# Hybrid decoder layer on eight cores: new order of loads, norms, gate, softmax and retention, and all projection work of a sweep step in one place

## The chip, the cores and the metric

One Trainium2 chip, eight NeuronCores, one program on all of them. Each batch row of the four goes to two cores: both compute keys, values and retention state for all positions of the sequence they see, and each computes the output for every other 512-token tile. No core waits for another. The metric is device time in microseconds of the slowest core. Comparisons of two kernels are made on one chip.

## The reference, cut to what matters

One decoder layer, with x of 4 x 4096 x 1024, in three residual steps:

```
h  = rms_norm(x, g_mix);  proj = h @ w_in            # 3584 columns
rq, rk = rotary(...);     ro = chunkwise_retention(rq, rk, rv)
ro = rms_norm(ro, ret_gn_g) * silu(rg)               # 4 heads of 128
sq, sk = rms_norm(...)                               # 8 heads of 64
z = sq.sk / 8;  w = exp(log_sigmoid(z) + sum over later keys of log_sigmoid(-z))
so = w @ sv                                          # strictly causal "stick breaking"
x += concat(ro, so) @ w_out
x += softmax(rms_norm(hx @ w_xq) . rms_norm(m @ w_xk)) @ xv @ w_xo    # 256 memory tokens, 4 heads of 256
x += square(relu(rms_norm(x) @ w_up)) @ w_down       # hidden 4096
```

## The kernel before, in words

A core works on eight tiles of 512 tokens (T = 0 to 7, four blocks of 128 each) and on the memory (called MEMT). The odd tiles are its own, the output is for these; of the even ones it needs keys, values and state only. The program is written for each engine apart, with semaphores by hand. What an engine does is a list of *jobs* (tuples like `('sk', T, g)`), the same list for all engines; `pe_job`, `act_job`, `dve_job`, `pool_job` and `sp_job` each do their engine's part of a job or nothing. So the order of the list is the order on every engine's queue, and an engine never passes a job that it has to wait in.

`projection_mains` and `cross_mains` write a list of *mains*, each with *followers* and their distance in mains; `with_followers` puts them in one row. The jobs by name:

- `fs`, `ft` (with `ofs`/`oft` and `hfs`/`hft` for the two later norms): sum of squares of a block of 128 tokens, scale, transpose. Before, ScalarE squares with an accumulator (L1160) and makes the reciprocal root with Ln and Exp (L1162, L1164), GpSimd multiplies (L676, L727), TensorE transposes (L808), VectorE multiplies by the gain (L1304).
- `sk`, `sq`, `rg`, `rk`, `rq`, `rv`, `sv`: the pieces of the input projection, four groups of eight 512-column matmuls each (L821 and L831). `skn`/`skm`, `sqn`/`sqm`, `ron`/`rom`: head norms. `rgm`: the gate; ScalarE makes the sigmoid out of the bank with three passes (L1182 to L1186) and VectorE multiplies (L1390), and only then is the bank free.
- `qk`, `sc`, `ro`, `kv`: retention; in an own tile they all stand behind the projections.
- `wo`, `xq`, `xst`, `xs`, `xe`, `xn`, `pt`, `xa`, `wx`: output projection and cross-attention. A softmax unit is `xs` (scores of one block and two heads, L971; maximum, L1484), `xe` (Exp out of the bank into the one buffer `PBf`, L1209), `xn` (division, L1495), `pt` (transposes of two units, L981).

The list is cut into six windows. Window 0 is `open` (tiles 0 and 1, all eight PSUM banks). Windows 1 to 4 are `woven`: the list runs inside the sweep over the own tile o = 0, 1, 2, 3, whose 32, 64, 96 and 128 steps take banks 0 to 5, and the jobs share banks 6 and 7. Window 1 holds tiles 2 and 3, window 2 tiles 4 and 5, window 3 the memory and tiles 6 and 7, window 4 the cross-attention of own tiles 2, 0 and 1. Window 5 is `open` again (cross-attention of own tile 3), and then comes the MLP, which runs by itself.

A step t of a sweep takes 128 keys, 512 queries and two heads. TensorE: scores (L1036), carried sum (L1051), the triangle (`within`, L1058), column sums (L1069), values (L1080). ScalarE: three passes over 128 x 1024: Exp (L1225), Ln (L1230), Exp (L1236). VectorE: one copy of the column sums (L1547), which the carried sum of the next step waits for. `share` deals the jobs of the window out over its steps, in proportion to the width of a step, as two portions: 35% between the carried sum and the triangle, 65% at the end. VectorE has the same portions on either side of its copy; ScalarE does the first before its last pass, the second after the Ln of the next step.

Loads: SyncE issues the constants, the token rows (`xl`, L524, L526, L578), the stores of the bf16 weights to a scratch in HBM (L536) and their loads from it (L539, L588). GpSimd issues the casting loads: w_in (L629), and at the head of window 4 w_out, w_xq, xkvd and w_xo (L636 to L641); the first `wo` waits for all three weights on one semaphore, `ow_ld`. In the MLP a chunk of 512 hidden columns is 128 matmuls up (L771), then 128 down (L782), eight times; the down part waits for all squares of its own chunk (L1138).

## Time and profile before

| | |
|---|---|
| median of 3 runs | 2281.89 us (2281.68 to 2468.29) |
| the profiled execution, its own time | 2293.35 us |
| its span on the slowest core (core 4) | 2291.5 us (all cores 2271.5 to 2291.5) |
| PE busy | 1758.6 us, 77% |
| ACT busy | 1291.9 us, 56% |
| DVE busy | 910.0 us, 40% |
| POOL busy | 475.8 us, 21% |

The span is a row of stages, one after the other, and the shares of the whole span mix them: ScalarE is at 9 tenths in some slices and at 3 in others. So each stage is read by itself. A stage ends where VectorE copies the last attention output of a sweep (L1536), at 476.5, 734.7, 1098.2 and 1717.8 us; the first sweep step stands at 254.6 us, the first MLP matmul at 1827.0 us. Matmul records carry a duration of about 379 ns for 512 columns, though they follow each other faster; of TensorE the idle time is more telling than the busy time.

### The profile page before, as it was taken

Reading aid. Unit: us, or ns where it says so; the run is one execution under the profiler, and the core shown is the slowest. Engines: PE = TensorE matmul, PEld = TensorE weight load, DVE = VectorE, ACT = ScalarE, POOL = GpSimd, SP = SyncE. Lnnn points to the kernel's source line nnn. Section 1 sums busy time; section 2 is a strip of 40 time slices with the busy share of each in tenths; the row PEclk is TensorE's granted clock in tenths of the full one; section 3 lists DMA queues with packets and bytes.
Section 4 is the critical chain, followed back from the end, with each engine's and each line's share of the span. In section 5 each row is a group of like instructions: output and inputs, shape, how many; then the busy total and the mean of one; then the engine's idle time right before and its main releaser. Section 6 shows DMA issues by size and latency. Waiting matters only on the chain.

```text
span 2291.5 us, 30157 instructions; the slowest of 8 cores (2271.5 to 2291.5 us)
## 1 busy us (share of the span) xinstructions
PE 1758.6 (77%) x9032; PEld 672.0 (29%) x9032; DVE 910.0 (40%) x1452; ACT 1291.9 (56%) x1828; POOL 475.8 (21%) x399
## 2 busy tenths in 40 slices
PE   0087797778797798798077787688687599999999
PEld 0043232323232222232022222222223244444444
DVE  2045434544345443344133443433443433333333
ACT  1023456568885888898077697587672233333333
POOL 2065242423141222130111021022014200000000
PEclk9998678889997899899588898698798799999999
DMA  9811041302122411110800010020025162222203
GB/s 166 233 42 51 28 109 53 106 38 97 56 54 62 129 37 56 37 38 1 160 25 1 28 65 19 1 85 8 1 71 132 58 166 38 38 37 38 38 15 147
DMA packets 53737, 146.95 MB, mean 64 GB/s; under 512 B 5200, under 2 KB 26704, under 8 KB 46928
## 3 DMA queue, kind: packets, MB, share of 16 engines
q1 hardware_dynamic: 25936, 109.37, 14.2%
q0 software_dynamic: 27648, 35.65, 10.1%
q8 instruction: 82, 1.34, 0.2%
q14 instruction: 71, 0.58, 0.1%
HBM read 147.11 MB, written 32.51 MB: 78 GB/s over the span
## 4 chain that ended last, share of the span: by engine, by line
PE 59%; ACT 12%; issue 9%; DVE 8%; DMA 4%; POOL 4%; another core or an unknown queue 1%; SPq 1%; DVEq 0%; ACTq 0%; POOLq 0%
PE ps L771 10%; PE ps L782 10%; PE ps L831 6%; PE ps L1058 5%; PE ps L821 5%; PE ps L1036 4%; PE ps L1069 3%; PE ps L948 3%; PE ps L1051 2%; ACT s_PR L1160 2%; ACT s_AM L1236 2%; DMA s_PR<-w_xo 2%; PE ps L1080 2%; PE ps L1002 2%; PE ps L937 2%
## 5 line engine op out<-in xcount | busy, mean ns | idle before, releaser
L1547 DVE CAST s_AM<-ps 128x512 bf16<-128x512 f32 (+3 forms) x304 | 197.1, 648 | 472.3 <-PE ps L1069 470.9
L1230 ACT ACTIVATE s_AM<-s_AM 128x1024 bf16<-128x1024 f32 (+2 forms) x320 | 315.3, 985 | 0.4
L1225 ACT ACTIVATE s_AM<-ps 128x1024 f32<-128x1024 f32 (+3 forms) x256 | 241.1, 942 | 112.5 <-PE ps L1036 55.5
L1236 ACT ACTIVATE s_AM<-ps 128x1024 bf16<-128x1024 f32 (+3 forms) x256 | 240.7, 940 | 104.9 <-PE ps L1058 98.8
L1300 DVE TENSOR_TENSOR s_PR<-ps,s_PR 128x512 f32<-128x512 f32 x256 | 176.3, 691 | 285.6 <-PE ps L782 257.8
L782 PE MATMUL ps<-s_AM,s_KV 128*128 128x512 bf16 x1024 | 222.3, 379 | 14.5 <-ACT s_KV L1138 14.5
L1136 ACT ACTIVATE s_PR<-ps 128x512 f32<-128x512 f32 x128 | 76.4, 597 | 269.3 <-PE ps L771 269.0
L771 PE MATMUL ps<-s_KV,s_AM 128*128 128x512 bf16 x1024 | 225.0, 382 | 1.7 <-DVEq L1290 1.7
L1058 PE MATMUL ps<-s_AM,s_negU 128*128 128x512 bf16 (+3 forms) x640 | 200.5, 398 | 0.5 <-ACT s_AM L1230 0.3
L831 PE MATMUL ps<-s_PR 128*128 128x512 bf16 x672 | 185.9, 390 | 14.8 <-DVE s_PR L1402 8.5
L727 POOL TENSOR_SCALAR s_PR<-s_PR,s_st 128x1024 bf16<-128x1024 f32 x32 | 91.0, 2844 | 471.2 <-ACT s_st L1164 471.2
L808 PE MATMUL ps<-s_ident,s_PR 128*128 128x128 bf16 x528 | 53.1, 248 | 174.2 <-POOL s_PR L676 139.4
L1036 PE MATMUL ps<-s_AM,s_KV 64*128 64x512 bf16 (+3 forms) x640 | 128.8, 396 | 75.2 <-ACT s_AM L1236 58.1
L1160 ACT ACTIVATE s_PR<-s_PR 128x1024 bf16<-128x1024 f32 x66 | 69.5, 1053 | 162.6 <-DMA s_PR<-xv 79.5
L821 PE MATMUL ps<-s_PR 128*128 128x512 bf16 x416 | 132.4, 434 | 30.9 <-DVE s_AM L1390 16.9
L683 POOL TENSOR_TENSOR s_PR<-s_PR 128x512 bf16<-128x512 f32 x68 | 76.6, 1127 | 332.5 <-DVE s_PR L1328 308.5
L676 POOL TENSOR_SCALAR s_PR<-s_PR,s_st 128x1024 bf16<-128x1024 f32 x34 | 96.6, 2844 | 234.5 <-ACT s_st L1164 234.5
L782 PEld LDWEIGHTS ps<-s_AM,s_KV 128*128 128x128 bf16 x1024 | 99.6, 98 | 137.2 <-issue 18.2
L771 PEld LDWEIGHTS ps<-s_KV,s_AM 128*128 128x128 bf16 x1024 | 100.8, 98 | 124.6 <-issue 5.6
L1069 PE MATMUL ps<-s_AM,s_gsum 128*64 128x512 bf16 (+3 forms) x608 | 126.8, 414 | 0.0
L1080 PE MATMUL ps<-s_AM,s_KV 128*64 128x512 bf16 (+3 forms) x640 | 126.7, 393 | 0.0
L1304 DVE TENSOR_TENSOR s_PR<-ps,s_gcols 128x1024 bf16<-128x1024 bf16 x62 | 75.7, 1221 | 126.9 <-PE ps L808 126.4
(131 smaller groups left out, 2276.5 us busy)
## 6 DMA issues: line engine op xcount, KB each, us to landing
s_PR<-wscr SPq DMA_DIRECT2D x33, 1024.0 KB, 5.7
s_PR<-xv SPq DMA_DIRECT2D x48, 512.0 KB, 4.4
out<-s_PR SPq DMA_DIRECT2D x32, 512.0 KB, 2.7
s_AM<-w_up POOLq DMA_DIRECT2D x16, 512.0 KB, 7.4
s_AM<-w_down POOLq DMA_DIRECT2D x16, 512.0 KB, 7.0
s_PR<-out SPq DMA_DIRECT2D x16, 512.0 KB, 17.5
s_KV<-w_in POOLq DMA_DIRECT2D x6, 1024.0 KB, 31.6
wscr<-s_KV SPq DMA_DIRECT2D x6, 1024.0 KB, 21.6
```

What stands on the lines that cost most here:

```text
L771: ins = pe.matmul(bank(g % 4), WUc[wb][:, kc, j * 128:(j + 1) * 128], hmT[:, t4, kc, :], start=kc == 0, stop=kc == 7)
L782: ins = pe.matmul(bank(4 + g % 4), uTc[wb][:, j, blk * 128:(blk + 1) * 128], WDc[wb][:, j, nh * 512:(nh + 1) * 512], start=j == 0, stop=j ...
L821: ins = pe.matmul(out, W[:, k, g * 128:(g + 1) * 128], hT[:, k, :], start=k == 0, stop=k == 7)
L831: ins = pe.matmul(out, hT[:, k, blk * 128:(blk + 1) * 128], W[:, k, :], start=k == 0, stop=k == 7)
L1036: ins = pe.matmul(bank(zb)[:, cs], skT(kb // 4)[pl, pr, (kb % 4) * 128:(kb % 4 + 1) * 128], sqT[o % 2][pl, pr, cs], start=True, stop=di < 0)
L1058: ins = pe.matmul(bank(2 * (t % 2) + hh)[:, cs], negU[:], Lb[t % 2][:, hh, cs], start=False, stop=True, skip_group_check=True)
L1069: ins = pe.matmul(bank(5)[64 * hh:64 * hh + 64, cs], gsum[:], Lb[t % 2][:, hh, cs], start=step == 0, stop=True, skip_group_check=True)
L1225: act.activation(out=Ebuf[t % 2][:, :, cs], in_=zwide(t, cs), func=AF.Exp, **kw).then_inc(sm['a_E'], 1)
L1230: act.activation(out=Lb[t % 2][:, :, cs], in_=Ebuf[t % 2][:, :, cs], func=AF.Ln, bias=1.0).then_inc(sm['a_L'], 1)
L1236: act.activation(out=wT[t % 2][:, :, cs], in_=zwide(t, cs), func=AF.Exp, **kw).then_inc(sm['a_w'], 1)
L1300: dve.tensor_tensor(out=ysl, in0=bank(4 + g % 4), in1=ysl, op=ALU.add).then_inc(sm['f_y'], 1)
L1547: dve.tensor_copy(out=CSb[t % 2][:, cs], in_=bank(5)[:, cs]).then_inc(sm['a_cs'], 1)
```

## The change

- **Start.** Positions and frequencies are loaded first, then two blocks of rows, then the other constants. The rotary table's second half (ScalarE's Sin, VectorE's two passes, stores) becomes a job `rt` behind the norms of tile 0; tiles 0 and 1 get their table by VectorE copies instead of a trip through HBM. The stores of the weights become jobs (`ws`) behind `('sv', 0, 0)`.
- **Norm.** A block's norm is three jobs: `fs` (VectorE, squares with accumulator), `fr` (ScalarE, Ln and Exp of one column), `fh` (VectorE, scale), ahead of `ft`. GpSimd has no part in it.
- **Gate.** VectorE copies the bank of `rg` to `SG` at once; ScalarE makes the sigmoid out of `SG` (`rgs`), VectorE multiplies there (`rgm`).
- **Retention.** Pieces run in the order rk, rq, rv, rg, sk, sq, sv; from rg on one projection group and one retention job take turns.
- **Softmax.** `xs` copies the bank to one of two `PBf` buffers and takes the maximum, which frees the bank; ScalarE works in place there. `pt` is one unit instead of two. The units of heads 0 and 1 lie among the second half of `xq`, those of heads 2 and 3 among `pt` and `xa`.
- **Weights of the output.** w_out is loaded behind `('sq', 7, 3)`, w_xq and w_xo behind `('sv', 7, 3)`, each with its own semaphore.
- **Sweep.** `values(t - 1)` stands ahead of `within(t)`, and `share` deals 0% and 100%: all jobs of a step stand behind its column sums.
- **MLP.** Up of chunk c + 1 stands ahead of down of chunk c.

The places that the prediction speaks of, in the order in which instructions stand:

SyncE's queue, from the loads of the first rows on, before (`s_PR<-xv` are rows of x; `wscr` is the weights' scratch, `rotd` the rotary table's):

```order
L524 DMA s_PR<-xv 128x1024
L526 DMA s_PR<-xv 128x1024
L528 DMA rotd<-s_AM 128x2048
L530 DMA rotd<-s_AM 128x2048
L533 DMA s_PR<-rotd 128x2x256 x2
L536 DMA wscr<-s_KV 128x4096 x4
L536 DMA wscr<-s_PR 128x4096
L536 DMA wscr<-s_KV 128x4096 x2
L539 DMA s_PR<-wscr 128x4096 x2
L578 DMA s_PR<-xv 128x1024 x4
```

and of the change:

```order
L599 DMA s_PR<-xv 128x1024 x4
L606 DMA rotd<-s_AM 128x2048
L608 DMA rotd<-s_AM 128x2048
L613 DMA s_PR<-rotd 128x2x256
L603 DMA wscr<-s_KV 128x4096 x6
L603 DMA wscr<-s_PR 128x4096
L599 DMA s_PR<-xv 128x1024 x4
L613 DMA s_PR<-rotd 128x2x256
L622 DMA s_PR<-wscr 128x4096 x3
```

With the two of L557, which stand ahead of the constants, six row loads instead of two are now issued ahead of the seven stores to `wscr`; those of the last two blocks of tile 1 (in the second x4) still stand behind them.

TensorE in window 4, one step of the sweep in the query projection (`s_KV` in L1036 is the keys, `s_negO` the carried sum, `s_negU` the triangle, `s_gsum` the column sums; L948 is the projection), before:

```order
L1036 MATMUL ps<-s_AM,s_KV 128x512 x2
L1051 MATMUL ps<-s_AM,s_negO 128x512 x2
L948 MATMUL ps<-s_PR 128x512 x2
L1058 MATMUL ps<-s_AM,s_negU 128x512 x2
L1069 MATMUL ps<-s_AM,s_gsum 64x512 x2
L1080 MATMUL ps<-s_AM,s_KV 64x512 x2
L948 MATMUL ps<-s_PR 128x512 x4
```

and of the change (L1077 scores, L1092 carried sum, L1121 values, L1099 triangle, L1110 column sums, L988 and L1011 the cross-attention's matmuls, L997 its sums of squares):

```order
L1077 MATMUL ps<-s_AM,s_KV 128x512 x2
L1092 MATMUL ps<-s_AM,s_negO 128x512 x2
L1121 MATMUL ps<-s_AM,s_KV 64x512 x2
L1099 MATMUL ps<-s_AM,s_negU 128x512 x2
L1110 MATMUL ps<-s_AM,s_gsum 64x512 x2
L988 MATMUL ps<-s_PR 128x512 x5
L997 MATMUL ps<-s_onec,s_AM 128x1 x8
L1011 MATMUL ps<-s_PR 128x256
```

The two matmuls that stood between carried sum and triangle are gone from there, the values have moved up in front of the triangle, and the whole portion stands behind the column sums.

VectorE in window 4, two softmax units (`s_AM` and `s_PR` as source of the division are the buffer `PBf`), before:

```order
L1484 TENSOR_REDUCE s_st<-ps 128x2
L1486 SCALAR_TENSOR_TENSOR s_st<-s_st 128x2
L1502 COPY s_PR<-ps 128x8x128
L1492 RECIPROCAL s_st<-s_st 128x2
L1495 TENSOR_TENSOR s_PR<-s_AM,s_st 128x512
L1484 TENSOR_REDUCE s_st<-ps 128x2
L1486 SCALAR_TENSOR_TENSOR s_st<-s_st 128x2
L1492 RECIPROCAL s_st<-s_st 128x2
L1495 TENSOR_TENSOR s_PR<-s_AM,s_st 128x512
```

and of the change:

```order
L1548 COPY s_PR<-ps 128x512
L1549 TENSOR_REDUCE s_st<-ps 128x2
L1554 SCALAR_TENSOR_TENSOR s_st<-s_st 128x2
L1560 RECIPROCAL s_st<-s_st 128x2
L1563 TENSOR_TENSOR s_PR<-s_AM,s_st 128x512
L1570 COPY s_PR<-ps 128x4x128
L1548 COPY s_AM<-ps 128x512
L1549 TENSOR_REDUCE s_st<-ps 128x2
L1554 SCALAR_TENSOR_TENSOR s_st<-s_st 128x2
L1560 RECIPROCAL s_st<-s_st 128x2
L1563 TENSOR_TENSOR s_PR<-s_PR,s_st 128x512
L1570 COPY s_PR<-ps 128x4x128
```

A unit now has a copy out of PSUM ahead of its maximum, the transposes' copy comes once a unit, and the divisions take turns between two buffers.

The diff, cut to its core:

```diff
+def front_chain(m, at, nxt):
+
+    put = []
+    i0, i1, i2, i3 = at
+    put += [(i0 - 2, ('fs', nxt, 0)), (i0 - 1, ('fr', nxt, 0)), (i0, ('fh', nxt, 0)), (i1, ('ft', nxt, 0))]
+    put += [(i0 - 1, ('fs', nxt, 1)), (i0, ('fr', nxt, 1)), (i1, ('fh', nxt, 1)), (i2, ('ft', nxt, 1))]
+    if nxt != MEMT:
+        put += [(i1, ('fs', nxt, 2)), (i2, ('fr', nxt, 2)), (i3, ('fh', nxt, 2)), (i3 + 1, ('ft', nxt, 2))]
+        put += [(i2, ('fs', nxt, 3)), (i3, ('fr', nxt, 3)), (i3 + 1, ('fh', nxt, 3)), (i3 + 2, ('ft', nxt, 3))]
+    for i, key in put:
+        a = min(i, len(m) - 1)
+        m[a][1].append((i - a, key))
...
+    proj['rg'] = [(('rg', T, h), [(2, ('rgs', T, h)), (4, ('rgm', T, h))]) for h in range(4)]
...
+        ret = []
         for h in range(4):
+            ret += [(('sc', T, h, k), []) for k in range(3)]
             if h:
+                ret.append((('ro', T, h - 1), [(3, ('ron', T, h - 1)), (5, ('rom', T, h - 1))]))
+        ret.append((('kv', T), []))
+        ret.append((('ro', T, 3), [(3, ('ron', T, 3)), (5, ('rom', T, 3))]))
+        m = proj['rk'] + proj['rq'] + proj['rv']
+        late = proj['rg'] + proj['sk'] + proj['sq'] + proj['sv']
+        for i, x in enumerate(late):
+            m.append(x)
+            m.append(ret[i])
+        m.append(ret[16])
+    elif T == 0:
+        m = proj['sk'] + proj['rk'] + proj['rv'] + proj['sv'] + [(('kv', T), [])]
     else:
+        m = proj['rk'] + proj['rv'] + proj['sk'][:2] + [(('kv', T), [])] + proj['sk'][2:] + proj['sv']
+    if nxt is not None:
+        front_chain(m, [i for i, (k, _) in enumerate(m) if k[0] == 'sv'], nxt)
...
+        d = ((0, 1, 2, 3), (0, 1, 2, 3), (0, 1, 1, 2), (0, 0, 0, 0))[b]
+        m.append((('wo', o, b, 1), [(x, (k, o, b)) for x, k in zip(d, ('ofs', 'ofr', 'ofh', 'oft'))]))
+    xq = [(('xq', o, d), [(1 if d == 3 else 2, ('xst', o, d // 2))] if d % 2 else []) for d in range(8)]
+    xs = [[(('xs', o, b, hp), [(1, ('xe', o, b, hp)), (2, ('xn', o, b, hp))]) for b in range(4)] for hp in range(2)]
+    pt = [[(('pt', o, b, hp), []) for b in range(4)] for hp in range(2)]
+    xa = [(('xa', o, d), []) for d in range(8)]
+    m += xq[:4]
     for b in range(4):
+        m += [xq[4 + b], xs[0][b]]
+    for b in range(4):
+        m += [pt[0][b], xs[1][b]]
+    for b in range(4):
+        m += [xa[b], pt[1][b]]
+    m += xa[4:]
     for b in range(4):
         m.append((('wx', o, b, 0), []))
...
+            if k == ('sv', 0, 0):
+                res += [('ws', p) for p in ('sk', 'rk', 'rv', 'sv', 'rq', 'rg', 'sq')]
...
+            if k == LAST_RING:
+                res.append(('ow', 0))
+            if k == ('sv', 7, 3):
+                res.append(('ow', 1))
...
-        for frac in (0.35, 0.65):
+        for frac in (0.0, 1.0):
...
+        sp.dma_start(out=posi, in_=posd).then_inc(sm['const_ld'], 16)
+        sp.dma_start(out=invf, in_=invfd).then_inc(sm['const_ld'], 16)
+        for b in range(2):
+            sp.dma_start(out=XT[b][:], in_=x_rows(0, b)).then_inc(sm['x_ld%d' % b], 16)
...
+        mlp_pe_up(pe, 0)
         for c in range(8):
+            if c < 7:
+                mlp_pe_up(pe, c + 1)
+            mlp_pe_down(pe, c)
...
             tail(t)
+            if t > lo:
+                values(t - 1)
             some(n1)
             within(t)
             column_sums(t)
-            if t > lo:
-                values(t - 1)
             some(n2)
         values(hi - 1)
 
...
-            act.activation(out=dst, in_=src, func=AF.Square, accum_out=st[:, s0:s0 + 1]).then_inc(ss, 1)
+                f = 8 * O_RANK[T] + (4 if kind == 'hfr' else 0) + key[2]
+                s0, ss, rs, hb = 8 + 4 * (f % 2), sm['h_ss'], sm['h_rs'], sm['h_hb']
             act.wait_ge(ss, f + 1)
+            if f >= 2:
+                act.wait_ge(hb, f - 1)
...
+        elif kind == 'rgs':
+            rg = ('rg',) + key[1:]
+            n = SIG_N[rg]
+            freed(act, rg)
             if n >= 1:
-                freed(act, SIG_BY[n - 1])
-            k = me.inc(act.activation(out=SIGB, in_=bank(b), func=AF.Exp, scale=-1.0))
+                act.wait_ge(sm['sg_done'], n)
+            x = SG[(T // 2) % 2][:, key[2], :]
+            k = me.inc(act.activation(out=SIGB, in_=x, func=AF.Exp, scale=-1.0))
...
-                ins = act.activation(out=PBf[:, h, :], in_=bank(b)[:, h * 256:(h + 1) * 256], func=AF.Exp, scale=st[:, c:c + 1],
-                                     bias=st[:, 66 + h:67 + h], accum_out=st[:, 68 + h:69 + h])
-            ins.then_inc(sm['free%d' % b], 1)
+                ins = act.activation(out=PBf[n % 2][:, h, :], in_=PBf[n % 2][:, h, :], func=AF.Exp, scale=st[:, c:c + 1],
+                                     bias=st[:, s0 + 2 + h:s0 + 3 + h], accum_out=st[:, s0 + 4 + h:s0 + 5 + h])
+            ins.then_inc(sm['x_p'], 1)
...
+        elif kind in ('fs', 'fh'):
+            f = FRONT[('fs',) + key[1:]]
+            s0 = 4 * (f % 2)
+            if kind == 'fs':
+                dve.wait_ge(sm['x_ld%d' % (f % 2)], 16 * (f // 2 + 1))
+                if f >= 2:
+                    full(dve, FT_BY[f - 2])
+                dve.scalar_tensor_tensor(out=HB[f % 2], in0=XT[f % 2], scalar=1.0, in1=XT[f % 2], op0=ALU.mult, op1=ALU.mult,
+                                         accum_out=st[:, s0:s0 + 1]).then_inc(sm['f_ss'], 1)
+            else:
+                dve.wait_ge(sm['f_rs'], f + 1)
+                dve.tensor_scalar(out=HB[f % 2], in0=XT[f % 2], scalar1=st[:, s0 + 2:s0 + 3], scalar2=None,
+                                  op0=ALU.mult).then_inc(sm['f_hb'], 1)
...
+            dve.tensor_copy(out=SG[o % 2][:, h, :], in_=bank(b)).then_inc(free, 1)
...
+            if n >= 2:
+                dve.wait_ge(sm['x_pb'], n - 1)
+            dve.tensor_copy(out=PBf[n % 2], in_=bank(b).rearrange("p (h m) -> p h m", h=2))
+            dve.tensor_reduce(out=st[:, s0:s0 + 2], in_=bank(b).rearrange("p (h m) -> p h m", h=2), axis=AX.X,
+                              op=ALU.max).then_inc(free, 1)
+            freed(dve, key)
```

## Rows read from the trace of the kernel before

**Rows 1.** Stages: stretch, length, busy PE PEld DVE ACT POOL, clock, DMA share, GB/s.

```profile
0.00:254.50 254.50, 112.71 (x564) 54.88 (x564) 96.22 (x146) 51.20 (x96) 94.84 (x88) 0.91 0.49 113
254.50:476.50 222.00, 178.22 (x868) 63.59 (x868) 96.20 (x163) 119.59 (x172) 76.23 (x68) 0.80 0.24 74
476.50:734.70 258.20, 216.98 (x1172) 71.88 (x1172) 115.28 (x195) 208.07 (x260) 73.22 (x69) 0.92 0.23 64
734.70:1098.20 363.50, 299.88 (x1612) 99.91 (x1612) 150.68 (x246) 303.54 (x372) 80.42 (x73) 0.90 0.15 50
1098.20:1150.00 51.80, 3.02 (x16) 1.20 (x16) 0.97 (x3) 2.15 (x5) 3.83 (x5) 0.50 0.96 183
1150.00:1717.80 567.80, 434.54 (x2386) 146.95 (x2384) 225.97 (x367) 426.52 (x596) 92.86 (x48) 0.86 0.09 30
1717.80:1827.00 109.20, 67.09 (x369) 33.23 (x370) 48.35 (x82) 23.83 (x72) 35.44 (x22) 0.78 0.37 92
1827.00:2291.50 464.50, 446.14 (x2048) 200.32 (x2048) 176.32 (x256) 157.03 (x256) 18.94 (x26) 0.99 0.28 66
```

**Rows 2.** Timeline, start and length in us, engine, line, idle before and releaser.

```profile
31.98 0.33 SPq L526 DMA_DIRECT2D s_PR<-xv  x1
...
65.19 22.84 SPq L536 DMA_DIRECT2D wscr<-s_KV  x2
...
92.78 19.24 SPq L578 DMA_DIRECT2D s_PR<-xv  x4
104.05 1.06 ACT L1160 ACTIVATE s_PR<-s_PR 128x1024 bf16<-128x1024 f32 x1 [59.68 <-DMA s_PR<-xv]
...
114.26 2.29 PE L821 MATMUL ps<-s_PR,s_KV 128*128 128x512 bf16 x5 [1.48 <-DVE s_PR L1304]
...
155.37 5.00 PE L821 MATMUL ps<-s_PR,s_KV 128*128 128x512 bf16 x12 [1.48 <-DVE s_PR L1304]
```

**Rows 3.** Groups by line: count, busy us, mean ns, idle before and releaser.

```profile
L1230 ACT ACTIVATE s_AM<-s_AM 128x1024 bf16<-128x1024 f32 (+2 forms) x320 | 315.3, 985 | 0.4
L1236 ACT ACTIVATE s_AM<-ps 128x1024 bf16<-128x1024 f32 (+3 forms) x256 | 240.7, 940 | 104.9 <-PE ps L1058 98.8
...
L1160 ACT ACTIVATE s_PR<-s_PR 128x1024 bf16<-128x1024 f32 x66 | 69.5, 1053 | 162.6 <-DMA s_PR<-xv 79.5 <-PE ps L808 33.3 <-DVE s_st L1518 27.6
L1160 ACT ACTIVATION_READ_ACCUMULATOR s_PR<-s_PR 128x1 f32 x66 | 12.5, 189 | 0.0
L676 POOL TENSOR_SCALAR s_PR<-s_PR,s_st 128x1024 bf16<-128x1024 f32 x34 | 96.6, 2844 | 234.5 <-ACT s_st L1164 234.5
...
L1484 DVE TENSOR_REDUCE s_st<-ps 128x2 f32<-128x512 f32 x32 | 22.1, 691 | 58.1 <-PE ps L971 32.7 <-ACT s_AM L1209 25.4
L1273 DVE SCALAR_TENSOR_TENSOR s_AM<-s_AM 128x2048 f32<-128x2048 f32 x1 | 2.3, 2292 | 0.1
L1271 DVE TENSOR_SCALAR s_AM<-s_AM 128x2048 f32<-128x2048 f32 x1 | 1.2, 1227 | 0.1
```

**Rows 4.** Waits of PE in window 4: us, times, longest.

```profile
PE ps L971 <- ACT s_AM L1209: 38.8, 15, 3.8
...
PE ps L808 <- POOL s_PR L727: 21.8, 4, 5.9
PE ps L981 <- DVE s_PR L1495: 12.5, 3, 4.2
```

**Rows 5.** Waits of ACT in window 4.

```profile
ACT s_AM L1225 <- PE ps L1036: 44.9, 24, 4.9
ACT s_AM L1209 <- DVE s_PR L1495: 33.4, 21, 3.5
ACT s_AM L1236 <- PE ps L1058: 31.7, 27, 5.0
```

**Rows 6.** Timeline at the head of window 4.

```profile
1148.24 0.59 PE L937 MATMUL ps<-s_PR,s_AM 128*128 128x512 bf16 x1 [48.02 <-DMA s_PR<-w_xo]
```

**Rows 7.** Groups by line: the down matmuls of the MLP.

```profile
L782 PE MATMUL ps<-s_AM,s_KV 128*128 128x512 bf16 x1024 | 222.3, 379 | 14.5 <-ACT s_KV L1138 14.5
```

376 lines of the change are left out of this document (176 added, 200 removed).

## The prediction

> **What bounds the kernel now.** I read the stages first [rows 1]: they follow each other, so the time is their sum, and each has its own limit. Window 0 (254.5 us) holds little work: PE starts its first projection at 114.26 [rows 2]. Window 1 (222.0 us for 32 steps) has ScalarE busy for 119.6 and PE for 178.2 at a granted clock of 0.80: PE with its waits. In windows 2 and 3 ScalarE is busy for 208.1 of 258.2 and 303.5 of 363.5 us, so it is idle for 50 and 60; it is the limit, and PE keeps it waiting. Then 51.8 us in which nearly nothing runs. Window 4 has ScalarE busy for 426.5 of 567.8, idle for 141. Window 5 takes 109.2 us with no engine busy above 62%. The MLP is PE end to end: 2048 matmuls in 464.5.
>
> Next the waits of window 4, since it is the longest. PE waits for the softmax: 38.8 us until ScalarE's Exp gives a bank back, 12.5 until the division is done, 21.8 for GpSimd's scale [rows 4]. ScalarE waits 33.4 us until the division frees the only `PBf`, and 44.9 and 31.7 for scores and triangle from a PE that stands in those other waits [rows 5].
>
> **The change, part by part.** The sum is made against the profiled execution (2293.35 us; its span is 2291.5), which lies 11.5 us or 0.5% above the median of the runs shown.
>
> *Start, -64.* Now the third and fourth blocks of rows are issued on SP's queue behind stores that themselves wait for weights (22.84 us for the last two), at 92.78, and land at 104.05 [rows 2]. In the change they go out with the scales of the first two. The rows of blocks 0 and 1 come with the constants; I add 3 us for their bytes, so the angle passes end at 35 instead of 32. VectorE's square of 128x1024 is half of L1273's 2048 columns, 1.15 us; its scale half of L1271, 0.61 [rows 3]. With 11 us for a row load (92.78 to 104.05) and 5 us of norm on either side of it I reach the first projection at 56 (35 + 5 + 11 + 5). `rt` then holds VectorE for some 6 us (ScalarE's two Sin and a table load, then 2.3 + 1.2 and four small copies), while PE fills the eight banks. Tile 0 took 41 us from 114.26 to 155.37 with a load wait in it; without, 34, so to 90. But the last two blocks of tile 1 are still behind the weight stores, whose last now ends at 88.0 (65.19 + 22.84): landed at about 99, through the norm by 103. Tile 1 took 99 us from 155.37 to 254.5. Its VectorE gets four gate copies (0.69, as L1484) and four blocks of square and scale, 10 us more; its retention no longer stands alone at the end, 20 us less at most. I take 87: window 0 ends at 190. Bounds: -45 if tile 1 stays at 99 and starts 7 later, -85 if it takes 70.
>
> *Norm.* ScalarE loses 66 times 1.053 + 0.189 = 1.24 us [rows 3]: 6 times in window 2, 8 in window 3, 24 in window 4. GpSimd loses 66 times 2.84, which lies in front of the transposes. VectorE gets 66 times 1.76, 116 us in all; it is busy for 40% or less of windows 4 and 3, so there it hides. Without that cover it would be the rival below.
>
> *Window 1, -27.* PE's idle time is 222.0 - 178.2 = 44 us. The gate held a bank for three ScalarE passes and GpSimd's scale held the transposes; both go. The chain after the last retention head stays. I take half, 20, and 7 for the clock, which fell in such gaps. Bounds 0 and -45.
>
> *Windows 2 and 3, -27 and -33.* ScalarE's work becomes 208.1 - 7.5 = 200.6 and 303.5 - 9.9 = 293.6. The idle 50 and 60 shrink to 30 and 36, as PE's waits for GpSimd, gate and the retention's row of short jobs halve: 231 and 330. Bounds: idle unchanged (-8, -10), idle of 12 and 15 (-45, -55).
>
> *Load stop, -46.* PE waited 48.02 us for w_xo [rows 6] because one semaphore covers three weights issued after the window. Now w_out is issued nine steps ahead of the end; the other two are needed 12 and more steps later. Left are some 5 us: the rows of x for `wo` are still issued at the barrier, beside two large loads. Bounds -40 and -50.
>
> *Window 4, -114.* ScalarE's work: 426.5 - 24 x 1.24 = 396.7. Of its idle 141 us, 33.4 go with the second `PBf`; the rest mirrors PE's waits of 73 us [rows 4], of which the bank's 38.8 go (VectorE frees it in two passes of 0.69) and about half of the others. I keep 57 idle: 454. Bounds -50 (idle 120) and -140 (idle 31).
>
> *All jobs behind the column sums, values ahead of the triangle: 0.* In a step ScalarE has three passes of about 0.95 [rows 3], 2.85 us. From the end of Ln to its need of the scores after next these 2.85 are free, and triangle, sums, scores take some 1.1, which leaves room for 8 matmuls at 0.216 (464.5 less 14.5 and a few us at either end, over 2048). Window 4 has six a step. The values fill PE's wait for Ln, as two of the jobs' matmuls did. So I cost it at nothing, bounds -20 and, as a rival, a loss.
>
> *Window 5, -19.* Norm chains at its two ends lose GpSimd's 2.84 and ScalarE's 1.24 for 1.76 (2.3 us each, 5 together), and the softmax row, now with xq and xa among it, loses 14. Bounds -5, -30.
>
> *MLP, -14.5.* The eight waits for the squares of the own chunk, 14.5 us [rows 7], are covered by the next up part. The buffers' loads keep a whole part's time. Bounds -12, -15.
>
> Sum: 64 + 27 + 27 + 33 + 46 + 114 + 19 + 14.5 = 344.5; 2293.35 - 344.5 = 1949, and 0.5% less is **1940** for the median.
>
> *The clock, 0.* The mean granted clock is 0.80 in window 1 and 0.99 in the MLP [rows 1], where PE is densest and does the same on all eight cores. I leave each stage at its clock; held at 0.81 in all that is dense, the sum would be 1949 + 145 (worked out with the rivals). The Trainium skill (TensorE: Matmul & The Clock Gate, part 1, on the peak-current limiter) speaks against a change that packs PE: when several cores of a die are dense at once, the die is held at 13/16 of its clock. By that rule the time would be the clock rival's; the MLP's row disagrees with it, window 1's agrees.
>
> **Rivals.**
> *ScalarE stays as idle as it is* (10%): its idle comes from the sweep's own hand-overs, not from the jobs. Then windows 2, 3, 4 keep the shares busy of 0.806, 0.835, 0.751: 249, 352, 528 us, 96 more than forecast: 2045 in the profile, **2035**. For it: 44.9 + 31.7 of the waits are for scores and triangle [rows 5]. Against: they come together with PE's 73.
> *VectorE paces* (8%): a softmax unit costs it three passes of 0.69, one of half that and two small ones (I put 0.3 for both), 2.7 us; eight units are 22, and in the same ten steps ten copies of sums and twelve casts of xq and xa are 15 more: 37 us against 35 for ten of ScalarE's steps (454 over 128, times ten). If each unit also waits for its Exp in order, 20 us per tile (60) and 30 in windows 0 and 1: **2030**.
> *The clock is held at 0.81 where PE is dense* (5%): the MLP's 450 become 555, windows 0 and 1 gain 20 us less each: 145 more, 2094, **2084**.
> *Slower than before* (3%): the jobs in one place hold the scores after next. The 35% moved are two matmuls, 0.43 us a step, 0.87 at the clock's lower level of 1.2 GHz. If the room of 8 matmuls is not there, 288 steps of windows 2 to 4 lose 0.65 on average, 187 us, and block what else was won in them; start (-45), stop (-40) and MLP (-12) remain: 2293 - 97 + 187 = 2383, **2371**. It decides from 0.5 us a step on (97 and the 2%, 46, over 288); the granted clock of 0.86 to 0.92 in these windows says that such steps are rare.
> *It does not do what it says* (2%): the row loads still behind the stores, or w_out late because GpSimd's queue is; then start and stop gain 40 less and windows 1 to 4 a third: **2055**.
>
> **How the numbers follow.** Forecast 72%: 1940, its own range 1865 to 2020. The range goes up to **2060**, which takes in the first, second and last rival; what is left out is the clock, the slower case and the far ends of the forecast. What measurement can tell is about 2%, 45 us: slower 0.03 (that rival), within 2% 0.02 (the edges of the last rival and of the first), faster 0.95 (all else).
>
> **What would show it.** First projection near 55 us and first sweep step near 190; window 1 near 195; ScalarE's idle near 30, 36 and 57 us in windows 2, 3, 4; under 10 us between the third and fourth sweep; no wait of PE above 4 us in the softmax; up and down parts of 27.7 us without gap. It would be wrong if the copies of column sums in VectorE start late and PE waits for them at the carried sum, or if scores come late by more than before.

## The result and the profile after

The changed kernel takes **2093.01 us** (median of 4 runs, 2089.79 to 2096.8) against 2290.71 us for the kernel before in the same comparison: ratio **0.915, 95% interval 0.9095 to 0.9204**. The 2290.71 us are the median of four executions, one of which (2468.29 us) was in a slower state that comes with either kernel, and the ratio goes by the three others. Run again on another chip the changed kernel took 2095.58 us, ratio 0.9177 (0.916 to 0.9193). The forecast was 1940 with a range of 1865 to 2060: the direction was right, the gain was 200 us (profiled executions, 2293.35 to 2093.8) where 345 were forecast, and the time lies above the range.

The profiled execution (slowest core 1, span 2092.0 us) by the same seven stages as [rows 1], the load stop now inside window 4. Columns: stretch, length, busy time of PE, PEld, DVE, ACT, POOL (with counts), granted clock, DMA share, GB/s.

```profile
0.00:207.80 207.80, 110.06 (x564) 53.40 (x564) 125.07 (x190) 38.95 (x73) 61.41 (x76) 0.90 0.58 136
207.80:411.30 203.50, 162.30 (x868) 61.72 (x868) 114.44 (x192) 109.09 (x156) 52.80 (x60) 0.94 0.24 81
411.30:669.60 258.30, 217.94 (x1172) 73.03 (x1172) 130.27 (x217) 202.15 (x248) 55.70 (x63) 0.96 0.26 64
669.60:1008.40 338.80, 292.81 (x1612) 100.13 (x1612) 166.86 (x273) 295.48 (x356) 61.51 (x68) 0.96 0.23 63
1008.40:1548.80 540.40, 448.65 (x2400) 148.49 (x2400) 280.42 (x477) 405.85 (x552) 25.97 (x26) 0.88 0.14 43
1548.80:1643.20 94.40, 64.90 (x368) 31.84 (x369) 65.94 (x118) 15.13 (x56) 12.75 (x14) 0.84 0.44 106
1643.20:2092.00 448.80, 444.95 (x2048) 200.94 (x2048) 176.66 (x256) 156.96 (x256) 19.00 (x26) 0.99 0.30 69
```

Against [rows 1]: the work left ScalarE and GpSimd nearly as planned (ScalarE's 202.15, 295.48 and 405.85 us in windows 2 to 4 stand beside the forecast 200.6, 293.6 and 396.7; GpSimd falls from 92.86 to 25.97 in window 4), and VectorE took it. The stages did not follow. Window 2 is as long as before, 258.3 to 258.2 us, though ScalarE does 6 us less in it. In the trace of before, core 4, the slowest, had a granted clock of 0.81 in the first part of window 1, while core 0 ran the same program at 0.97 (core 4 first, then core 0):

```profile
259.00:323.00 64.00, 57.00 (x288) 20.51 (x287) 26.86 (x42) 39.04 (x57) 26.92 (x21) 0.81 0.31 82
```

```profile
259.00:323.00 64.00, 53.27 (x301) 20.64 (x306) 29.46 (x44) 40.63 (x58) 30.12 (x26) 0.97 0.30 104
```

Cores 4 and 5 took 223 and 221 us for window 1, the six others 211; in the changed kernel the median core takes 203.5 and no core was at that level. So about 11 of the 18.5 us that window 1 lost are this clock and not the change.

| stage | before | forecast | measured |
|---|---|---|---|
| window 0 | 254.5 | 190 | 207.8 |
| window 1 | 222.0 | 195 | 203.5 |
| window 2 | 258.2 | 231 | 258.3 |
| window 3 | 363.5 | 330 | 338.8 |
| load stop and window 4 | 619.6 | 459 | 540.4 |
| window 5 | 109.2 | 90 | 94.4 |
| MLP | 464.5 | 450 | 448.8 |

What TensorE and ScalarE wait for in window 4 now (columns: waiting engine and line, releaser; us, times, longest us), to be held against [rows 4] and [rows 5]:

```profile
PE ps L847 <- DVE s_PR L1377: 17.5, 5, 4.6
PE ps L1092 <- DVE s_AM L1615: 12.8, 2, 12.4
```

```profile
ACT s_AM L1256 <- PE ps L1077: 61.6, 48, 6.1
ACT s_AM L1267 <- PE ps L1099: 29.2, 20, 13.5
ACT s_AM L1256 <- PE ps L1081: 12.9, 13, 3.2
```

The softmax waits of 38.8 and 12.5 us are gone, and no wait of ScalarE for `PBf` is left. In their place TensorE waits for VectorE: for the norm's scale (L1377), for the copies of the cross-attention, and once 12.4 us for the copy of the column sums. These waits for VectorE rose from 27 to 78 us (from the first to the last scores of the window). ScalarE's wait for scores (L1256) went up, from 44.9 and 6.6 us before to 61.6 and 12.9. One wait that [rows 4] left out is gone too, that of TensorE for ScalarE's last pass of the sweep; before it was

```profile
PE ps L1036 <- ACT s_AM L1236: 32.2, 23, 2.1
```

and it is 0.4 us now.

The decisive rows are those of a single step. TensorE in window 4 of the changed kernel, one step with no wait between any two of the rows (columns: start, length, engine, line, operation; a row ends while the next has begun, so the start times are what to read):

```profile
1343.59 0.39 PE L1077 MATMUL ps<-s_AM,s_KV 64*128 64x512 bf16 x2
1343.82 0.38 PE L1092 MATMUL ps<-s_AM,s_negO 64*128 64x512 bf16 x2
1344.12 0.41 PE L1121 MATMUL ps<-s_AM,s_KV 128*64 128x512 bf16 x2
1344.46 0.60 PE L1099 MATMUL ps<-s_AM,s_negU 128*128 128x512 bf16 x2
1345.00 0.41 PE L1110 MATMUL ps<-s_AM,s_gsum 128*64 128x512 bf16 x2
1345.34 1.47 PE L1043 MATMUL ps<-s_PR 128*128 128x512 bf16 x6
1346.74 0.39 PE L1077 MATMUL ps<-s_AM,s_KV 64*128 64x512 bf16 x2
```

Scores 0.23, carried sum 0.30, values 0.34, triangle 0.54, column sums 0.34, six matmuls of jobs 1.40: **3.15 us of TensorE** from one step's scores to the next. ScalarE in the same place (its Exp starts at 1344.13 and at 1347.29) needs 3.0:

```profile
1344.13 1.02 ACT L1256 ACTIVATE s_AM<-ps 128x1024 f32<-128x1024 f32 x1 [0.36 <-PE ps L1077]
1345.16 1.02 ACT L1267 ACTIVATE s_AM<-ps 128x1024 bf16<-128x1024 f32 x1
1346.09 1.05 ACT L1261 ACTIVATE s_AM<-s_AM 128x1024 bf16<-128x1024 f32 x1
1347.29 1.02 ACT L1256 ACTIVATE s_AM<-ps 128x1024 f32<-128x1024 f32 x1
```

So in this step TensorE is full and ScalarE, 5% shorter, is the one that waits. The prediction had it the other way round. In the trace of before a step with the same six matmuls of jobs, without a wait, takes 3.03 us of TensorE from scores to scores:

```profile
1340.58 0.39 PE L1036 MATMUL ps<-s_AM,s_KV 64*128 64x512 bf16 x2
...
1343.61 0.39 PE L1036 MATMUL ps<-s_AM,s_KV 64*128 64x512 bf16 x2
```

### The profile page after: what moved, and what is told of

The parts are those of the page before. It is cut to its first block, busy times and chain, and to the rows that moved or that the text cites. A ratio compares the mean times of both kernels' runs of the same rounds, so it can differ in the third digit from the quotient of the medians.

```text
span 2092.0 us, 30376 instructions; the slowest of 8 cores (2079.6 to 2092.0 us)
## 1 busy us (share of the span) xinstructions
PE 1741.6 (83%) x9032; PEld 669.5 (32%) x9032; DVE 1059.7 (51%) x1718; ACT 1223.6 (58%) x1697; POOL 289.1 (14%) x333
## 3 DMA queue, kind: packets, MB, share of 16 engines
q1 hardware_dynamic: 25392, 108.85, 15.4%
## 4 chain that ended last, share of the span: by engine, by line
PE 70%; DVE 11%; issue 8%; ACT 4%; DMA 3%; POOLq 1%; POOL 1%; SPq 1%; DVEq 0%; ACTq 0%
PE ps L807 11%; PE ps L821 11%; PE ps L870 8%; PE ps L1099 7%; PE ps L1077 5%; PE ps L1121 4%; PE ps L1110 4%; PE ps L859 4%; PE ps L1092 3%; PE ps L988 3%; PE ps L976 3%; PE ps L1043 2%; DMA s_PR<-xv 2%; DVE s_AM L1615 1%; POOLq L668 1%
## 5 line engine op out<-in xcount | busy, mean ns | idle before, releaser
L1615 DVE CAST s_AM<-ps 128x512 bf16<-128x512 f32 (+3 forms) x304 | 197.2, 649 | 469.9 <-PE ps L1110 469.7
L1256 ACT ACTIVATE s_AM<-ps 128x1024 f32<-128x1024 f32 (+3 forms) x256 | 241.2, 942 | 163.5 <-PE ps L1077 87.4
L1267 ACT ACTIVATE s_AM<-ps 128x1024 bf16<-128x1024 f32 (+3 forms) x256 | 240.8, 941 | 36.9 <-PE ps L1099 34.5
L1099 PE MATMUL ps<-s_AM,s_negU 128*128 128x512 bf16 (+3 forms) x640 | 193.4, 386 | 2.4 <-ACT s_AM L1261 2.1
L870 PE MATMUL ps<-s_PR 128*128 128x512 bf16 x672 | 173.4, 389 | 25.8 <-DVE s_PR L1331 9.2
L1077 PE MATMUL ps<-s_AM,s_KV 64*128 64x512 bf16 (+3 forms) x640 | 126.3, 390 | 31.8 <-ACT s_AM L1267 17.1
L847 PE MATMUL ps<-s_ident,s_PR 128*128 128x128 bf16 x528 | 47.7, 236 | 114.5 <-DVE s_PR L1363 82.7
L1092 PE MATMUL ps<-s_AM,s_negO 64*128 64x512 bf16 (+3 forms) x608 | 116.9, 380 | 20.5 <-DVE s_AM L1615 20.5
L859 PE MATMUL ps<-s_PR 128*128 128x512 bf16 x416 | 108.8, 388 | 28.7 <-DVE s_AM L1449 8.6
L1121 PE MATMUL ps<-s_AM,s_KV 128*64 128x512 bf16 (+3 forms) x640 | 131.0, 406 | 1.2 <-DVE s_AM L1604 1.1
L1110 PE MATMUL ps<-s_AM,s_gsum 128*64 128x512 bf16 (+3 forms) x608 | 123.5, 403 | 0.0
L1256 ACT ACTIVATE s_AM<-ps,s_dbias 128x1024 f32<-128x1024 f32 x64 | 71.2, 1112 | 60.5 <-PE ps L1077 59.5
L765 POOL TENSOR_TENSOR s_AM<-s_PR 128x512 bf16<-128x512 bf16 x32 | 33.1, 1038 | 451.9 <-DVE s_PR L1540 418.3
L870 PEld LDWEIGHTS ps<-s_PR 128*128 128x128 bf16 x672 | 58.0, 99 | 102.9 <-issue 52.8
```

Source lines behind the costliest of these rows:

```text
L859: ins = pe.matmul(out, W[:, k, g * 128:(g + 1) * 128], hT[:, k, :], start=k == 0, stop=k == 7)
L870: ins = pe.matmul(out, hT[:, k, blk * 128:(blk + 1) * 128], W[:, k, :], start=k == 0, stop=k == 7)
L1077: ins = pe.matmul(bank(zb)[:, cs], skT(kb // 4)[pl, pr, (kb % 4) * 128:(kb % 4 + 1) * 128], sqT[o % 2][pl, pr, cs], start=True, stop=di < 0)
L1099: ins = pe.matmul(bank(2 * (t % 2) + hh)[:, cs], negU[:], Lb[t % 2][:, hh, cs], start=False, stop=True, skip_group_check=True)
L1110: ins = pe.matmul(bank(5)[64 * hh:64 * hh + 64, cs], gsum[:], Lb[t % 2][:, hh, cs], start=step == 0, stop=True, skip_group_check=True)
L1121: ins = pe.matmul(bank(4)[64 * hh:64 * hh + 64, cs], svv(kb // 4)[:, kb % 4, c0:c0 + 64], wT[t % 2][:, hh, cs], start=step == 0, stop=True ...
```

## The experiments

Each edit is made to the changed kernel unless it says otherwise. Ratios are to the kernel before on the same chip; a difference of two ratios times 2283 us is given as us, with 0.9177 for the changed kernel. The stages in the table are read in each one's profile; here window 4 runs from its first scores to its last scores and holds the load stop, which makes 606.3 us before. "Own" is TensorE's own time in window 4: its length less what TensorE waited; it holds the stretches at a lower clock. Each row is one core of one execution. The eight cores of the changed kernel take 518 to 528 us for window 4, own 429 to 439, so a difference of less than 10 us between two rows in these columns says little.

| kernel | ratio | W0 | W1 | W2 | W3 | W4 | own |
|---|---|---|---|---|---|---|---|
| before | 1 | 254.7 | 222.6 | 258.2 | 363.5 | 606.3 | 427 |
| e4, before with the new sweep | 1.0187 | 252.9 | 221.0 | 272.2 | 365.0 | 623.6 | 440 |
| changed | 0.915 | 207.9 | 204.1 | 258.4 | 338.8 | 527.6 | 439 |
| changed, again | 0.9177 | 208.6 | 203.2 | 259.0 | 339.6 | 525.7 | 429 |
| e1, split | 0.9223 | 207.6 | 197.2 | 264.3 | 356.4 | 519.7 | 426 |
| e2, values late | 0.9075 | 208.1 | 203.1 | 255.5 | 337.2 | 503.2 | 411 |
| e3, both | 0.8999 | 208.4 | 192.7 | 258.0 | 340.7 | 494.7 | 413 |
| e10, sums by values | 0.9103 | 208.5 | 201.0 | 252.8 | 343.4 | 509.9 | 418 |
| e15, values behind jobs | 0.911 | 206.3 | 197.4 | 257.6 | 345.1 | 511.7 | 428 |
| e6, less TensorE | 0.887 | 208.8 | 207.4 | 259.0 | 336.2 | 456.5 | 362 |
| e7, more ScalarE | 0.9303 | 208.7 | 208.8 | 263.1 | 353.2 | 530.0 | 436 |
| e8, rows first | 0.9138 | 189.2 | 207.4 | 259.0 | 336.4 | 515.8 | 428 |
| e14, scale on GpSimd | 0.9331 | 220.7 | 213.8 | 261.1 | 346.3 | 529.7 | 425 |
| e12, load at head | 0.9179 | 206.2 | 207.5 | 259.0 | 339.5 | 527.0 | 420 |
| e13, together | 0.8856 | 188.9 | 196.3 | 255.8 | 342.4 | 482.8 | 412 |
| e16, together at 20% | 0.8813 | 188.7 | 196.7 | 248.8 | 340.5 | 479.5 | 410 |

### Which engine is the limit: e6 and e7

```
-  for k in range(8):   # output projection, cross query, cross output: start=k == 0, stop=k == 7
+  for k in range(4):   #                                               start=k == 0, stop=k == 3
```

> The changed kernel with 4 of the 8 contraction matmuls left out in the output projection, the cross-attention query and the cross output projection (half of these three products is not computed). In window 4 this takes away 285 of 570 matmuls of 0.23 us, 66 us of TensorE's work, and nothing of ScalarE's. Theory A (TensorE is the limit of window 4 with ScalarE close behind it): window 4 falls from 540 by 50 to 70 us, windows 2 and 3 keep their 258 and 339. Theory F (ScalarE is the limit, as the prediction had it): window 4 falls by less than 20 us. Time 2020 by A (7 us more in window 5), 2070 by F.

Measured: 2020.64 us, ratio 0.887 (0.8855 to 0.8885), 70 us less. Window 4 falls by 71 us for the 66 us taken away, windows 2 and 3, which hold none of these three products, stay. So e6 speaks of window 4 alone.

```
   act.activation(out=Lb[t % 2][:, :, cs], in_=Ebuf[t % 2][:, :, cs], func=AF.Ln, bias=1.0)
+  act.activation(out=XTRA[:], in_=lnb16[:, 0:1].to_broadcast([128, 384]), func=AF.Exp)
```

> The changed kernel with one more pass of 128x384 in ScalarE in each of the 320 sweep steps, about 0.48 us each, behind Ln. Added in windows 2, 3 and 4: 31, 46 and 61 us of ScalarE's work. Theory A (both engines are near the limit, TensorE first): window 4, where ScalarE is idle for 134 of 540 us, grows by 15 to 35 us, window 3, idle for 43 of 339, by 25 to 40, window 2 by 10 to 25: 2150 to 2190. Theory F (ScalarE is the limit): all of it, 138 us and more in window 1: 2230 or more. Pure TensorE limit: under 2120.

Measured: 2120.68 us, ratio 0.9303 (0.9288 to 0.9319), 29 us more. The extra pass was shorter than I had put it. The stages of this kernel, windows 2 to 4 (columns as in the first fence):

```profile
417.50:680.60 263.10, 222.23 (x1174) 73.66 (x1174) 130.51 (x216) 226.00 (x312) 55.70 (x63) 0.93 0.25 63
680.60:1033.80 353.20, 301.77 (x1614) 106.24 (x1614) 167.40 (x272) 326.97 (x452) 61.40 (x68) 0.95 0.23 61
1033.80:1563.80 530.00, 438.57 (x2359) 147.06 (x2359) 272.12 (x465) 439.45 (x670) 25.97 (x26) 0.89 0.13 41
```

ScalarE has 24 us more in window 2 and the stage grows by 5; 31 more in window 3 and 14; 39 more in window 4 and **2** (4 against the second execution of the changed kernel). The two runs are each other's mirror: in window 4 a microsecond of TensorE is worth a microsecond, one of ScalarE next to nothing. In window 3 nearly half of ScalarE's added time shows, in window 2 a fifth. That TensorE sets the pace there as well was not tried from TensorE's side. The time, 2120.68, stands at the edge of what was put down for a pure TensorE limit (under 2120) and below the range of theory A.

### What the sweep's new order cost: e1 to e4, e10, e15

```
   e1:  -  for frac in (0.0, 1.0):
        +  for frac in (0.35, 0.65):
   e2:     tail(t)
        -  if t > lo:
        -      values(t - 1)
           some(n1)
           within(t)
           column_sums(t)
        +  if t > lo:
        +      values(t - 1)
           some(n2)
```

e3 has both edits. e4 is the kernel before with the two edits reversed, so with only the new order of the sweep.

> The changed kernel with one thing undone: in each sweep step 35% of the jobs stand ahead of the triangle and 65% behind the column sums again (values stay ahead). Theory A (TensorE's own work fills a sweep step, 3.15 us against ScalarE's 3.0, so where the jobs stand is worth little): within 10 us of the changed kernel's 2093. Theory B (the jobs in one place hold back the scores after next, since ScalarE's waits for scores grew from 27.8 to 44.3 us in window 2 and from 51.5 to 74.5 in window 4): window 2 falls from 258 to about 245 and window 4 from 540 to about 515, so about 2050. Theory C (one place helps, since it takes a stop out of each step): over 2110.

> The changed kernel with the values behind the column sums again and the jobs still in one place. Here nothing fills TensorE's wait for Ln ahead of the triangle. Theory A (TensorE has no such wait to fill, it comes late to the triangle): within 10 us of 2093. Theory C (the values ahead cover a wait of about 0.3 us, the length of the values, in each of 288 steps): window 2 at 270, window 3 at 355, window 4 at 570, so about 2150. Theory B (the jobs in one place are what hurts, the values are harmless): same as A for this kernel.

> The changed kernel with the sweep step as in the kernel before: 35% of the jobs ahead of the triangle, values behind the column sums. Theory A: within 10 us of 2093, because the two orders exchange work of the same length. Theory B: 2050, as with the split alone. Theory C (the new sweep order is worth something by itself): 2110 to 2130.

> The kernel before with only the sweep's new order (values ahead of the triangle, all jobs behind the column sums). Theory A: within 10 us of the kernel before, 2280 to 2300. Theory B: slower by 20 to 60 us, the growth in windows 2 to 4, since the jobs of the norm in front of TensorE still wait for GpSimd and now stand in one block before the scores after next. Theory C: faster by 15 to 40 us.

Measured: e1 2104.19 us, ratio 0.9223 (0.9207 to 0.9239), 10 us more. e2 2073.03, 0.9075 (0.9017 to 0.9134), 23 less. e3 2052.28, 0.8999 (0.8981 to 0.9017), **41 us less**. e4 2324.62, **1.0187** (1.0167 to 1.0207), 43 us slower than the kernel before. The new order of the sweep, which I had costed at nothing, costs 40 us in either kernel, though not in the same windows: in the kernel before 14 us of it are in window 2, where the changed kernel has none of it. None of the three theories had e1 and e3 together: the split alone makes it worse, the values alone make it better, and with the values back the split is worth another 17 us. (12 to 13 by the executions of e2 at 2064.02 and 2063.49 us; in its third, 2082.03, the granted clock of cores 0 to 3 was 0.92 to 0.93 for 0.94.) In windows 1 and 4 it shortens (10 and 9 us; 9 and 8 on the median core), in windows 2 and 3 it lengthens by some 3 each. ScalarE's waits, over the whole kernel, show why the two edits do not add up:

| kernel | ScalarE waits for scores (L1256 <- L1077) | for the triangle (L1267 <- L1099) |
|---|---|---|
| changed | 146.9 | 49.3 |
| e1, split | 65.2 | 173.4 |
| e2, values late | 147.8 | 33.7 |
| e3, both | 71.9 | 102.6 |

Jobs ahead of the triangle trade waits for scores for waits for the triangle, and the values ahead of it add to the latter: 16 us without jobs there, 71 with them.

Why do the values ahead cost anything, when TensorE issues the same matmuls? Two theories were left: the array pays at each change between whole and half columns or rows, or the triangle comes too late.

```
   e10:    if t > lo:
               values(t - 1)
           some(n1)
        +  column_sums(t)    # with its own wait for Ln
           within(t)
        -  column_sums(t)
           some(n2)
   e15 (from e3):
           column_sums(t)
        +  some(n2)
           if t > lo:
               values(t - 1)
        -  some(n2)
```

> The changed kernel with the column sums ahead of the triangle, right behind the values, so that the two operations that use half of the array's columns stand side by side while the values stay ahead of the triangle. Theory D (each change between the array's whole and half forms costs TensorE about 0.1 us; the values ahead added one such change to each step): TensorE's own work in window 4 falls from 439 us to 410 or less, and the time is 2030 to 2065. Theory E (what hurt was that the triangle comes later behind the scores): the triangle is later still here by 0.24 us, ScalarE's waits for it in window 4 rise from 29 to over 60 us, TensorE's own work stays at 439, and the time is 2110 or more.

> The kernel with the sweep step as before (2052) and one edit more: the values stand behind the jobs instead of beside the column sums. The triangle is where it was, and TensorE's work is the same; only the two operations that use half of the array's columns are apart, with whole-array jobs between them, one change of form more in a step. Theory D (a change of form costs TensorE 0.10 to 0.12 us): window 4 up by 15 us or more, all windows by 25 to 45 us, 2077 to 2097. Theory E (the values ahead hurt because they delayed the triangle): 2052 and within 8 us, since nothing here delays it.

Measured: e10 2074.54 us, ratio 0.9103 (0.909 to 0.9117), 17 less than the changed kernel; ScalarE's waits for the triangle in window 4 rise from 29 to 50.8 us. That is neither forecast (2030 to 2065, or 2110 and more), and e10 does not part the two theories: with their own wait for Ln the sums often come late behind the values. In this step of e10 they start 0.39 us after them, where a pair before its like takes 0.24:

```profile
1344.27 0.41 PE L1122 MATMUL ps<-s_AM,s_KV 128*64 128x512 bf16 x2
1344.66 0.41 PE L1111 MATMUL ps<-s_AM,s_gsum 128*64 128x512 bf16 x2
```

Where its 17 us come from stays open. e15 2078.87 us, 0.911 (0.9094 to 0.9126), **25 us more than e3** with the triangle untouched: its waits of ScalarE for the triangle are 52.6 us against 52.1. TensorE's own time in window 4 rises by 15 of the stage's 17 us, its waits by 2. So this is in the main the price of the form, at the low end of what was expected, 25 us over 320 steps; a small part may be the scores, which now stand behind the values (ScalarE's waits for them in window 4 are 31.9 us for 23.0). A step of e3, at full clock:

```profile
1303.98 0.39 PE L1077 MATMUL ps<-s_AM,s_KV 64*128 64x512 bf16 x2
1304.21 0.38 PE L1092 MATMUL ps<-s_AM,s_negO 64*128 64x512 bf16 x2
1304.52 0.82 PE L1043 MATMUL ps<-s_PR 128*128 128x512 bf16 x3
1305.18 0.59 PE L1099 MATMUL ps<-s_AM,s_negU 128*128 128x512 bf16 x2
1305.71 0.41 PE L1110 MATMUL ps<-s_AM,s_gsum 128*64 128x512 bf16 x2
1305.95 0.38 PE L1121 MATMUL ps<-s_AM,s_KV 128*64 128x512 bf16 x2
1306.26 1.04 PE L1043 MATMUL ps<-s_PR 128*128 128x512 bf16 x4
```

and one of e15:

```profile
1346.41 0.39 PE L1077 MATMUL ps<-s_AM,s_KV 64*128 64x512 bf16 x2
1346.64 0.38 PE L1092 MATMUL ps<-s_AM,s_negO 64*128 64x512 bf16 x2
1346.95 0.82 PE L1043 MATMUL ps<-s_PR 128*128 128x512 bf16 x3
1347.61 0.59 PE L1099 MATMUL ps<-s_AM,s_negU 128*128 128x512 bf16 x2
1348.13 0.41 PE L1110 MATMUL ps<-s_AM,s_gsum 128*64 128x512 bf16 x2
1348.47 1.04 PE L1043 MATMUL ps<-s_PR 128*128 128x512 bf16 x4
1349.44 0.41 PE L1121 MATMUL ps<-s_AM,s_KV 128*64 128x512 bf16 x2
1349.78 0.39 PE L1077 MATMUL ps<-s_AM,s_KV 64*128 64x512 bf16 x2
```

Read the starts. In e3 the column sums (128\*64) hold TensorE for 0.24 us, since the values behind them have the same form, and the values 0.31. In e15 each of the two has another form behind it and takes 0.34: 0.13 us more a step, with the same matmuls. Times the 128 steps of window 4 that is 17 us, what the stage grew by. Times all 320 steps it would be 42 us, and 25 were measured: in windows 1 to 3 (5, 0 and 4 us more) most of it is lost in waits that are there in any case. The changed kernel's step above shows the same 0.34 twice.

### The rest of the change: e14, e12, e5, e8

e14 moves the norm's scale (`fh`, `ofh`, `hfh`) back to GpSimd; the square stays on VectorE.

```
-  dve.tensor_scalar(out=HB[f % 2], in0=XT[f % 2], scalar1=st[:, s0 + 2:s0 + 3], ...)
+  pool.tensor_scalar(out=HB[f % 2], in0=XT[f % 2], scalar1=st[:, s0 + 2:s0 + 3], ...)
```

> The changed kernel with the norm's scale back on GpSimd (66 passes, 2.84 us each in the kernel before, for 0.71 on VectorE); square and everything else stay. In the kernel before TensorE waited for these passes 5.1, 2.8, 13.4 and 17.0 us in windows 1 to 4. Theory A (these waits are all that the scale's move could bring, since TensorE is the limit and the rest is hidden): 15 to 40 us slower than the changed kernel, 2108 to 2133. Rival G (the move replaced them by waits for a VectorE that now comes late to its copies): 2093 and within 10 us. Rival H (the scale stood on the path of each tile's front, as the prediction had it with half of all waits): over 2145.

Measured: 2131.6 us, ratio 0.9331 (0.9315 to 0.9347), 35 us more: window 0 takes 13 of it, window 1 takes 10, window 3 takes 7.5, window 5 takes 7, window 2 and window 4 take 2 to 3 each. TensorE's largest new wait in window 4 is

```profile
PE ps L859 <- POOL s_PR L752: 20.8, 4, 6.7
```

The time is in theory A's range, at its upper end, but the stages do not follow the waits of before that the theory goes by: window 1 grows by 10 us for 5.1, window 3 by 7.5 for 13.4, and window 4 by 2 (4 against the second execution) for 17.0. In window 4 it is as rival G says: the changed kernel waits in the same place for VectorE's scale, 17.5 us in the rows above. The move pays at the start and in windows 1 and 3.

e12 issues the three output weights at the head of window 4 again, each with its own semaphore.

```
   pool.wait_ge(sm['p_end'], 4)
+  pool.dma_start(out=WO, in_=w_out_v).then_inc(sm['wo_ld'], 16)
+  pool.dma_start(out=WQ, in_=w_xq_v).then_inc(sm['wq_ld'], 16)
   ...                                   # the memory tensors
+  pool.dma_start(out=WX, in_=w_xo_v).then_inc(sm['wx_ld'], 16)
```

> The changed kernel with the loads of the three output weights issued at the head of window 4 again, in the order w_out, w_xq, memory tensors, w_xo, but with one semaphore each. In the kernel before TensorE waited 48.0 us there. Theory A (the early issue is what removed the stop): the output projection waits for w_out alone, 2 MB, about a third of the 48 us and the rows beside it, so 15 to 25 us more, 2108 to 2118. Rival (the single semaphore was the whole cost): under 5 us more, 2098 or less. Rival (all of the loads come late together): 2125 or more.

Measured: 2097.2 us, ratio 0.9179 (0.9163 to 0.9195): no difference (0.5 us). The rival holds: net of all, the early issue brought nothing. TensorE's wait at the first output projection is for w_out alone now,

```profile
1036.46 1.01 PE L975 MATMUL ps<-s_PR,s_AM 128*128 128x512 bf16 x2 [21.80 <-DMA s_PR<-w_out]
```

against 48.02 us in [rows 6]: 26 by the semaphores. The other 21.80 the early issue does take away, and it gives them back elsewhere. VectorE at the head of window 4 of the changed kernel:

```profile
1033.64 0.69 DVE L1528 TENSOR_TENSOR s_PR<-ps,s_PR 128x512 f32<-128x512 f32 x1 [14.68 <-DMA s_PR<-xv]
```

and TensorE behind it:

```profile
1035.08 0.61 PE L1092 MATMUL ps<-s_AM,s_negO 64*128 64x512 bf16 x2 [12.42 <-DVE s_AM L1615]
```

VectorE stands for 14.68 us before the residual add, for the rows of x; the copy of column sums (L1615) is behind it in its queue, and so the sweep stands for 12.42 us. The rows are late because SP issues them behind the barrier at the window's head, and GpSimd comes late to it. In the changed kernel (first row) and in e13, where w_xo is issued later (second):

```profile
1029.52 0.63 POOL L671 DMA_DIRECT2D s_PR<-xkvd  x1 [24.99 <-POOLq L668]
```

```profile
987.01 0.63 POOL L671 DMA_DIRECT2D s_PR<-xkvd  x1 [8.35 <-POOLq L668]
```

L668 is GpSimd's drain before the barrier. With the loads of w_xq and w_xo issued just ahead it stands for 24.99 us and opens the barrier 20 us after the window's first scores: w_xo was issued at 998.69 and took 29.5 us to land, to 1028.2, and SP issues the rows at 1028.91. With w_xq alone it stands for 8.35: that load landed at 985.73, and SP issues the rows at 986.40. In e12, with no load ahead of it, SP's rows go out at 1012.30, with the first scores. So the early loads moved the stop from the weights to the rows.

e5 is the kernel before with the MLP's new order alone.

> The kernel before with only the MLP's new order, the next chunk's up matmuls ahead of the down matmuls. The eight waits for the squares of the own chunk, 14.5 us in the rows, go; the MLP falls from 464.5 to 450: about 2266 against 2281 for the kernel before. Rival (the denser MLP is held at a lower granted clock, 0.81, as two cores were for 145 us of it in another run of this study): 2285 or more on the slowest core.

Measured: 2272.43 us, ratio 0.9934 (0.9914 to 0.9954), 15 us less; the MLP stage takes 448.8 us, as forecast, and the time lies 6 us above the forecast.

e8 moves the weight stores behind the last row loads of tile 1.

```
-  if k == ('sv', 0, 0):
+  if k == ('rk', 1, 1):
       res += [('ws', p) for p in ('sk', 'rk', 'rv', 'sv', 'rq', 'rg', 'sq')]
```

> The changed kernel with the seven weight stores moved on SP's queue behind the last row loads of tile 1. In the changed kernel those rows landed at 108.4, and the chain shows 20.9 us for them. Theory A: they land by 90, and window 0 falls from 207.8 to 190 to 195, the rest unchanged: about 2078. Rival: the ring's first weights, which wait for all stores, come late instead, and window 1 gives it back: 2093. Second rival: window 0 is set by the projections and the weights' own arrival, not by these rows: 2093 with window 0 unchanged.

Measured: window 0 189.2 us, 19 less; the median 2085.19, ratio 0.9138 (0.9095 to 0.9182), only 9 less and with a wide interval. Core 4 lost 28 us in the MLP of this execution (476.5 for 448.8), of which more below. The fastest execution, 2067.95 us, has no core with a mean clock below 0.939 and lies 24 us below the changed kernel by its ratio. The gain in window 0 was not given back in windows 1 to 3.

### Together: e13 and e16

e13 is e3 with e8's edit, and w_xo issued behind the first output projection, so behind the barrier. e16 is e13 with `frac in (0.2, 0.8)`.

> Three edits to the changed kernel together: the sweep step as before (35% of the jobs ahead of the triangle, values beside the column sums), the weight stores behind the last row loads of tile 1, and w_xo issued after the first output projection instead of beside the rows of x. By the single runs: 2052 for the sweep, 18.7 us less in window 0 from the rows (measured there at 189.2 for 207.8), and up to 8 us less at the head of window 4. If the parts add up: 2020 to 2035. If the rows' gain is given back later (as the median of that run alone, 2085, would have it): 2045.

> The three edits together (2023) with 20% instead of 35% of the jobs ahead of the triangle. With all jobs in one place windows 2 and 3 were 2.5 and 3.5 us shorter than at 35%, and windows 1 and 4 10.4 and 8.5 us longer. If the share matters smoothly: 2015 to 2028, so no difference that counts. If the gain of 35% comes from any job being there at all: 2023. If it comes from the size: 2030.

Measured: e13 2023.25 us, ratio 0.8856 (0.8839 to 0.8874); e16 **2011.61 us, 0.8813 (0.8797 to 0.8829)**, 83 us less than the changed kernel and the fastest that was run. The parts add up: 41 from the sweep, 19 in window 0, and 12 in window 4 beside e3. In e3 VectorE still waits 13.08 us for the rows of x and TensorE 11.08 behind it; in e13 both waits are gone, so w_xo ahead of the drain is what had delayed them. The smaller share gives 10 us more, of it 7 in window 2; none of the three forecasts for e16 had that, and why it does is open.

> The changed kernel itself once more, so that its difference to the sweep's variants is read on one chip and with more runs. Expected 2085 to 2100, a ratio of 0.912 to 0.920 to the kernel before.

Measured: 2095.58 us, 0.9177 (0.916 to 0.9193), as expected.

## Why the prediction was wrong in size

The step that failed is the sum of the sweep's step, and with it the claim that ScalarE is the limit of windows 2 to 4. It put triangle, column sums and scores at 1.1 us and found room for 8 matmuls of jobs in ScalarE's 2.85. The carried sum is missing from it, and the values are put into a wait of TensorE for Ln that the traces do not show: in window 4 of the changed kernel the triangle waits for Ln for 0.5 us in all. With both the changed kernel's step has 1.75 us of TensorE beside the jobs (0.23 + 0.30 + 0.34 + 0.54 + 0.34), so there is room for 5, and the window has six. The terms that hang on it are windows 2 to 4 and the 0 for the sweep's new order.

- **ScalarE is the limit of windows 2 to 4: wrong for window 4, and in windows 2 and 3 true at most in part.** It was read off ScalarE's busy share, 0.80 to 0.84 [rows 1], while TensorE stood at 0.77 to 0.84 in the same rows at a clock of 0.86 to 0.92. Per step both need about 3 us; that a full step takes TensorE 3.03 us could be read in the trace of before. e6 and e7 show the limit of window 4 in the changed kernel, from both sides. What the 7.5, 9.9 and 30 us less of ScalarE brought by themselves no run took apart. TensorE's waits for ScalarE's last pass, a sign of it, were 7.7, 18.2 and 32.2 us before and are 3.2, 12.8 and 0.4 in the changed kernel; with the old sweep order (e3) they are 8.7, 15.4 and 3.4. So in windows 2 and 3 it was little, and in window 4 it may have been as much as 29 us (32.2 less 3.4).
- **PE's waits halve: wrong.** TensorE's waits were 41, 62 and 179 us in windows 2 to 4 before and are 40, 45 and 89 in the changed kernel (windows as in the table, the stop of 48 in the 179). In window 2 the wait for GpSimd's scale was 2.8 us before, and what went was replaced by waits for VectorE's copies. The part in window 4 was right: the softmax waits and the stop are gone.
- **All jobs behind the sums and the values ahead: 0, wrong by 40 us** (e3, e4). The bound was -20 to a loss, and the loss was kept for a rival that named one mechanism of two: scores held up by jobs. That happens, and costs 12 to 17 us (e3 against e2, ScalarE's waits for scores 71.9 against 147.8). The other, the values ahead, costs 23 or more (e2), and behind it is one change of the array's form more in each step (e15: 25 us). The triangle, which comes later, is the likely rest: ScalarE's waits for it grow by 16 us where the values stand ahead of it without jobs (e2 to the changed kernel); no run has that part alone. Behind this stands a sentence of the Trainium skill (TensorEngine Tiling (Array Packing), Key Properties) that I had not weighed: "Changing tiling mode (not just tile) drains the TensorE". The traces agree: 0.24 us for a pair of half-column matmuls before their like, 0.31 to 0.34 before another form.
- **Start, -64: measured -47.** The first projection stands at 55.76 us, forecast 56. The miss is the last two row loads of tile 1 behind the weight stores, 20.92 us in the chain of waits, which landed at 108.4 and not at 99. With the rows first window 0 is 189 us (e8, e13). That this is near the forecast of 190 is luck: the forecast had the rows behind the stores, as they were.

```profile
55.76 1.87 PE L859 MATMUL ps<-s_PR,s_KV 128*128 128x512 bf16 x4 [1.75 <-DVE s_PR L1331]
```

```profile
87.50 20.92 DMA s_PR<-xv
```

- **Window 1, -27: measured -18.5**, and -30 with the old order of the sweep (e3). Some 11 us of either are the clock of 0.81 that core 4 had before; on the median core window 1 went from 211 to 203.5, and to 194 in e3. So the change itself brought 8 us of the forecast 27, 17 with the old sweep.
- **Load stop, -46:** the stop for w_xo went, 26 us of it by the semaphores (e12). The 5 us that I left for the rows of x were 12.42, behind a drain that waits for the loads issued ahead of it; I had looked at the rows beside the loads, not at the barrier behind them.
- **Window 4, -114:** with the stop -79 for -160. Of the 81 us missed, 33 are the sweep (e3) and 12 the late barrier (e13 against e3), which leaves 36 that no run took apart. ScalarE's idle time, all of them together, was forecast at 57 and measured at 134.5 (540.4 less 405.85), since TensorE is full. TensorE's waits leave a mark in the clock too; around the stop for the rows of x it was 0.67:

```profile
1028.00:1048.00 20.00, 12.92 (x53) 3.56 (x53) 6.73 (x11) 8.21 (x11) 1.17 (x2) 0.67 0.44 159
```

- **Window 5, -19: measured -14.8. MLP, -14.5: measured -15.7**, -15 alone (e5).
- **The clock, 0:** it rose to 0.94 to 0.96 in windows 1 to 3; the rival with a clock held at 0.81 did not come in the profiled run. Part of the rise in window 1, from 0.80, is that core 4 had been at 0.81 there before. The prediction took that 0.80 as a row that agrees with a rule of the Trainium skill (TensorE: Matmul & The Clock Gate, part 1) on a whole die; in the trace it was cores 4 and 5, while cores 6 and 7 of that die stood at 0.97 in the same stretch. The level came in none of the changed kernel's stages; e8 had it, below.
- **VectorE paces: partly.** It is busy for 280 of 540 us in window 4, so it does not pace, but 78 of the 89 us that TensorE waits there are for it. Of the rivals with a reason that the runs bear out, "ScalarE stays as idle as it is" came near, with idle that comes from the sweep's own steps. Its 2035 holds an error of adding: 249, 352 and 528 are 114 us more than the forecast's 231, 330 and 454, not 96, which makes 2052. The clock rival's 2084 lies nearest to the measured time by luck; its clock of 0.81 did not come.

How much of the rest of window 4 is TensorE's step and how much the waits for VectorE was not taken apart by a run.

## What to carry to other kernels

Before an engine is called the limit, add up one step of each engine from the start times of a stretch without waits: a busy share of 0.8 on two engines does not say which of them waits. Here the two sums lay within 5% (3.15 and 3.0 us), and what decided was one run with less work for the one and one with more for the other. Order TensorE's work so that matmuls of one form stand together; moving an operation to fill a wait that is not there costs its changes of form. What the critical engine had waited for an engine is only a rough guide to what relieving that engine brings: the work goes to another engine, and the wait can go with it, as the norm's scale shows (17.0 us of waits in window 4 before, 2 to 4 us gained).

## What the runs showed that I had not expected

A drain on GpSimd waits for the loads that GpSimd has issued: 24.99 us behind two weight loads, and 8.35 behind one, each time over within 1 us of the landing of the last.

A change of the array's form has a price of its own: 0.07 to 0.10 us more than the same pair before its like (0.24 against 0.31 and 0.34), in this kernel 25 us of 2052 for one more in each of 320 steps.

In e8, core 4 ran the first 145 us of the MLP at a granted clock of 0.81 with TensorE busy throughout, as did core 5, while core 6 of the same die was at 1.00 in the second part of it, with the same program. Core 4 first, then core 6:

```profile
1615.00:1680.00 65.00, 65.00 (x247) 26.83 (x247) 0.00 (x0) 36.82 (x60) 2.98 (x4) 0.81 0.61 162
1680.00:1760.00 80.00, 80.00 (x306) 33.18 (x305) 28.22 (x41) 22.09 (x36) 2.92 (x4) 0.81 0.19 27
```

```profile
1680.00:1760.00 80.00, 79.58 (x365) 36.24 (x372) 41.34 (x60) 20.86 (x34) 2.91 (x4) 1.00 0.19 27
```

So 0.81 can hit two cores of a die in the MLP as in window 1 of the kernel before, and this execution of e8 carries it. The same MLP ran at 0.99 on the slowest core of the changed kernel. What brings the level on was not tried.
